# Shift and scale by row products with c in PSUM, u made one 128-channel block at a time, and a reordered last group

### Which function is being tuned?

```
mod = c @ w_mod + b_mod                      # c: 1 x 1024, w_mod: 1024 x 3072
shift, scale, gate = split(mod, 3)
u = layer_norm(x) * (1 + scale) + shift      # x: 1024 x 1024
proj = u @ w_in                              # z, xbc, dt, sc_b, sc_c, sc_x, sc_g
xbc = silu(causal_conv4(xbc));  y = ssd_scan(x, dt, a, B, C)   # 32 heads, 8 groups
y_a = rmsnorm_per_group(y * silu(z)) @ w_branch_a
y_b = (silu(sc_g) * sc_b * causal_conv3(sc_c * sc_x)) @ w_branch_b
g_a, g_b = split(sigmoid(u @ w_gate + b_gate))
out = layer_norm(ALPHA * x + gate * ((g_a * y_a + g_b * y_b) @ w_out)) * ln_g + ln_b
```

### What was edited?

Shift and scale come from a transposed copy of w_mod, made on the host: for each block of 128 channels, one tile of 128 x 1024 for shift and one for scale, channels on partitions. TensorE broadcasts c once into both `ow` banks, and VectorE makes each total with one multiply-and-sum over 1,024 elements that starts from the bias. `mod_sums`, `mod_columns` and `acc_m` are gone. All of x is loaded before any of w_mod. u is made in eight blocks of 128 channels by all 1,024 rows instead of sixteen pieces, through one two-bank PSUM tile; GpSimd makes the low part of the first 512 rows, VectorE that of the second. GpSimd normalises the last chunk of x. Weight unit 2 is rounded after the last block of u, units 3 and 4 behind the first conv tap; before, all three were rounded between pieces of u. In the last group the RMS statistics, the attention matmul and one weight rounding change places, ScalarE waits for the last unit that really held its ring slot, and the gate's modulation steps are spread out singly.

```diff
-    gate_mods = {5: (0, 1), 8: (2, 3), 11: (4, 5), 14: (6, 7), 17: (8,)}
+    gate_mods = {5: (0,), 7: (1,), 8: (2,), 10: (3,), 11: (4,), 13: (5,), 14: (6,), 16: (7,), 17: (8,)}
...
-    jobs += [("P", i), ("yT", g - 1), ("A", g), ("Q", i), ("tap", i), ("hi", ("WA", 2 * g - 1, 0)), ("conv", i),
-             ("rms", g - 1), ("T", i - 1), ("WA", 2 * g - 2), ("GT", 0), ("T", i), ("WA", 2 * g - 1),
+    jobs += [("P", i), ("rms", g - 1), ("yT", g - 1), ("Q", i), ("tap", i), ("conv", i), ("hi", ("WA", 2 * g - 1, 0)),
+             ("T", i - 1), ("WA", 2 * g - 2), ("GT", 0), ("T", i), ("A", g), ("WA", 2 * g - 1),
...
+    def slot_before(n):
+
+        return max(m for m in range(n % RING, n, RING) if m not in whole_units)
...
-    w_sc = place("w_sc", [P, 2, QUARTERS, KT // 2, HALF], at=u_at)
+    w_sc = place("w_sc", [P, 2, KT, D], at=u_at)
...
-    acc_m = place("acc_m", [P, QUARTERS, HALF], at=cv_at + 4096)
+    c_row = place("c_row", [1, D], at=bt_at)
+    b_scale1 = place("b_scale1", [P, KT], at=xw_at + 7488)
...
+    tbs = nc.alloc_psum_tensor("tbs", [P, SEQ], F32)
+    tb = [tbs[:, HALF * k:HALF * (k + 1)] for k in range(2)]
+    ows = nc.alloc_psum_tensor("ows", [P, SEQ], F32)
+    ow = [ows[:, HALF * k:HALF * (k + 1)] for k in range(2)]
...
-    def u_lo(tensor_tensor, eng, p, done, masked):
-
-        f = u_order[p]
-        kt, t = divmod(f, 2)
+    def u_lo(tensor_tensor, eng, kt, t, done, masked):
+
         hs = slice(HALF * t, HALF * (t + 1))
-        tensor_tensor(u2[:, 1, kt, hs], uf[:, p % 2, :], u2[:, 0, kt, hs], ALU.subtract).then_inc(done, 1)
-        eng.wait_ge(done, u_lo_value(f))
+        eng.wait_ge(uhi_s, kt + 1)
+        parts = LO_PARTS if t == 0 else 1
+        for part in range(parts):
+            cs = slice(HALF * t + HALF // parts * part, HALF * t + HALF // parts * (part + 1))
+            last = tensor_tensor(u2[:, 1, kt, cs], uf[:, kt % 2, cs], u2[:, 0, kt, cs], ALU.subtract)
+        last.then_inc(done, 1)
+        eng.wait_ge(done, kt + 1)
         ends = u2[:, :, kt, hs].rearrange("p a (c n) -> p a c n", c=4)[:, :, :, P - HALO:P]
         mask = par[:, MASK + 4 * t:MASK + 4 * t + 4].unsqueeze(2).unsqueeze(1).broadcast_to([P, 2, 4, HALO])
         tensor_tensor(ends, ends, mask, ALU.mult).then_inc(masked, 1)
...
-            def load_quarter(qd):
-                for h in range(2):
-                    sp.dma_start(w_sc[:, h, qd, :, :], w_mod[qd, h]).then_inc(sc_in[2 * qd + h], 16)
+            def load_mod(kt):
+                for a in range(2):
+                    sp.dma_start(w_sc[:, a, kt, :], w_mod[kt, a]).then_inc(sc_in[kt], 16)
 
             sp.dma_start(par[:], par_in).then_inc(par_in_s, 16)
-            load_x(0, CH // 2)
-            load_quarter(0)
+            sp.dma_start(c_row[:], rows_in[0:1, R_C:R_C + D]).then_inc(c_in, 16)
+            load_x(0, CH)
             load_unit(0)
-            load_x(4, 5)
+            load_mod(0)
             load_unit(1)
-            load_x(5, CH)
-            for qd in range(1, QUARTERS):
-                load_quarter(qd)
+            for kt in range(1, KT):
+                load_mod(kt)
...
-                        act.wait_ge(used, n - RING + 1)
+                        act.wait_ge(used, slot_before(n) + 1)
...
+            def u_fill(kt):
+
+                act.wait_ge(x_filled, kt + 1)
+                act.wait_ge(mod_ready, 2 * kt + 2)
+                if kt >= 2:
+                    act.wait_ge(ulo_s, kt - 1)
+                    act.wait_ge(ulo_vec, kt - 1)
+                    act.wait_ge(uwin_s, kt - 1)
+                a_.activation(uf[:, kt % 2, :], tbs[:], ACT.Identity, bias=shift[:, kt:kt + 1],
                               scale=scale1[:, kt:kt + 1]).then_inc(uf_s, 1)
-                act.wait_ge(uf_s, p + 1)
-                a_.copy(u2[:, 0, kt, HALF * t:HALF * (t + 1)], uf[:, p % 2, :]).then_inc(uhi_s, 1)
-                if t:
-                    a_.copy(u_win[:, kt, :], uf[:, p % 2, HALF - WIN:HALF]).then_inc(uwin_s, 1)
+                act.wait_ge(uf_s, kt + 1)
+                a_.copy(u2[:, 0, kt, :], uf[:, kt % 2, :]).then_inc(uhi_s, 1)
+                a_.copy(u_win[:, kt, :], uf[:, kt % 2, SEQ - WIN:SEQ]).then_inc(uwin_s, 1)
...
-            split_hi(1)
-            for p in range(2):
-                u_fill(p)
+            split_hi(0)
             for c in range(CH // 2, X_BY_SCALAR):
                 normalise(c)
-            unit_after = {8: 2, 10: 3, 15: 4}
-            for p in range(2, 2 * KT):
-                u_fill(p)
-                if p in unit_after:
-                    split_hi(unit_after[p])
-                if p == 13:
+            for kt in range(KT):
+                u_fill(kt)
+                if kt == 0:
+                    split_hi(1)
+                if kt == KT - 1:
+                    split_hi(2)
...
+            pool.wait_ge(rstd_s, 2)
+            g_.tensor_scalar(xt[:, CH - 1, :], xt[:, CH - 1, :], rstd[:, CH - 1:CH], shift_x[:, CH - 1:CH], ALU.mult, ALU.add
+                             ).then_inc(xn_pool, 1)
+            split_lo(0)
+            for kt in range(KT):
+                u_lo(g_.tensor_tensor, pool, kt, 0, ulo_s, um_s)
+                if kt == 0:
+                    split_lo(1)
+                if kt == KT - 1:
...
-            def add_mod(qd, k):
-
-                h, j = divmod(k, KT // 2)
-                acc, rows, c_k = acc_m[:, qd, :], w_sc[:, h, qd, j, :], par[:, C_VEC + k:C_VEC + k + 1]
-                if j == 0:
-                    dve.wait_ge(sc_in[2 * qd + h], 16)
-                if k == 0:
-                    v.tensor_scalar(acc, rows, c_k, None, ALU.mult).then_inc(mod_s, 1)
-                else:
-                    dve.wait_ge(mod_s, KT * qd + k)
-                    v.scalar_tensor_tensor(out=acc, in0=rows, scalar=c_k, in1=acc, op0=ALU.mult, op1=ALU.add
-                                           ).then_inc(mod_s, 1)
+            def add_mod(kt):
+
+                dve.wait_ge(sc_in[kt], 32)
+                if kt == 0:
+                    dve.wait_ge(c_bank_s, 1)
+                    dve.wait_ge(b1_s, 1)
+                for a, start, total in ((0, par[:, B_MOD + kt:B_MOD + kt + 1], shift), (1, b_scale1[:, kt:kt + 1], scale1)):
+                    v.tensor_tensor_reduce(out=w_sc[:, a, kt, :], in0=w_sc[:, a, kt, :], in1=ows[:], scale=1.0, scalar=start,
+                                           op0=ALU.mult, op1=ALU.add, accum_out=total[:, kt:kt + 1]).then_inc(mod_ready, 1)
...
-            def mod_columns(qd):
-
-                kts, c0 = slice(QT * qd, QT * (qd + 1)), 2 * QT * qd
-                dve.wait_ge(mod_sum, qd + 1)
-                v.tensor_tensor(shift[:, kts], ow[1][:, c0:c0 + QT], par[:, B_MOD + c0:B_MOD + c0 + QT], ALU.add
-                                ).then_inc(mod_ready, 1)
-                v.scalar_tensor_tensor(out=scale1[:, kts], in0=ow[1][:, c0 + QT:c0 + 2 * QT], scalar=1.0,
-                                       in1=par[:, B_MOD + c0 + QT:B_MOD + c0 + 2 * QT], op0=ALU.add, op1=ALU.add
-                                       ).then_inc(mod_ready, 1)
-
-            for c in range(CH // 2):
+            v.tensor_scalar(b_scale1[:], par[:, B_MOD + KT:B_MOD + 2 * KT], 1.0, None, ALU.add).then_inc(b1_s, 1)
+            for c in range(CH // 2 + 1):
                 x_stats(c)
             x_rstd(0)
-            for k in range(KT):
-                add_mod(0, k)
-            x_stats(CH // 2)
-            mod_columns(0)
             for c in range(CH // 2 + 1, CH):
                 x_stats(c)
             x_rstd(1)
             dve.wait_ge(rstd_s, 2)
-            for c in range(X_BY_SCALAR, CH):
+            for c in range(X_BY_SCALAR, CH - 1):
                 v.tensor_scalar(xt[:, c, :], xt[:, c, :], rstd[:, c:c + 1], shift_x[:, c:c + 1], ALU.mult, ALU.add
                                 ).then_inc(xn_vec, 1)
-            for qd in range(1, QUARTERS):
-                for k in range(KT):
-                    add_mod(qd, k)
-                    if qd > 1 and k == 1:
-                        mod_columns(qd - 1)
-            mod_columns(QUARTERS - 1)
-            for f in u_by_vector:
-                p = u_order.index(f)
-                dve.wait_ge(uhi_s, p + 1)
-                u_lo(v.tensor_tensor, dve, p, ulo_vec, um_vec)
+            for kt in range(KT):
+                add_mod(kt)
+                for m in {0: [0], 1: []}.get(kt, [kt - 1]):
+                    u_lo(v.tensor_tensor, dve, m, 1, ulo_vec, um_vec)
+            u_lo(v.tensor_tensor, dve, KT - 1, 1, ulo_vec, um_vec)
...
+            def x_transposes(kt):
+
+                if kt:
+                    pe.wait_ge(uf_s, kt)
+                for c in range(CH):
+                    if kt == 0 and c % 4 == 0:
+                        pe.wait_ge(xn_act, X_BY_SCALAR if c else CH // 2)
+                    if kt == 0 and c == X_BY_SCALAR:
+                        pe.wait_ge(xn_vec, CH - 1 - X_BY_SCALAR)
+                        pe.wait_ge(xn_pool, 1)
```

(103 more changed lines are left out.)

### What does the profiler show before the change?

One profiled execution on the slowest core, in us unless ns is written; L12 is line 12 of the kernel. 1 busy time (PEld: TensorE's weight loads), 2 busy tenths in 40 slices (PEclk: granted clock), 3 DMA queues, 4 the chain that ended last, 5 costly groups with the idle time before them and its releaser, 6 DMA issues.

```text
span 579.9 us, 7030 instructions; the slowest of 8 cores (565.3 to 579.9 us)
## 1 busy us (share of the span) xinstructions
PE 526.5 (91%) x2588; PEld 429.9 (74%) x2588; DVE 270.6 (47%) x401; ACT 237.1 (41%) x309; POOL 309.9 (53%) x425
## 2 busy tenths in 40 slices
PE   0358998999999999999988999999999999998984
PEld 0346767888888888888867888888788888886541
DVE  3789556531454155335435244644243416325324
ACT  0635848543244343634234234432633263353200
POOL 1455870567257746964673149416921585483401
PEclk9998998999999999999997999999999999999988
DMA  7996040384217533564272054314341333346770
GB/s 231 342 341 229 1 146 10 136 303 132 110 37 227 189 129 109 152 240 169 111 249 77 4 180 141 133 59 159 109 146 37 145 132 106 97 141 252 232 276 36
DMA packets 25187, 87.79 MB, mean 151 GB/s; under 512 B 2753, under 2 KB 3009, under 8 KB 24130
## 3 DMA queue, kind: packets, MB, share of 16 engines
q1 hardware_dynamic: 25154, 87.35, 44.5%
HBM read 86.81 MB, written 0.52 MB: 151 GB/s over the span
## 4 chain that ended last, share of the span: by engine, by line
PE 59%; DVE 11%; DMA 10%; POOL 9%; issue 5%; ACT 4%; SPq 1%; DVEq 0%; POOLq 0%; ACTq 0%
PE pair L1072 9%; PE pair L1074 9%; PE pair L1073 9%; PE ow L1224 7%; POOL w_lo L666 7%; DMA raw<-w_units 5%; DVE acc_m L759 4%; PE tb L1257 4%; PE ow L1072 4%; PE ow L1074 4%; PE ow L1073 4%; PE ow L1097 3%; DMA xt<-x 3%; PE tb L1214 3%; DVE cv L874 3%
## 5 line engine op out<-in xcount | busy, mean ns | idle before, releaser
L666 POOL TENSOR_TENSOR w_lo<-raw,w_hi 128x256 fp32r<-128x256 f32 x336 | 245.6, 766 | 195.9 <-ACT w_hi L509 195.9
L1072 PE MATMUL pair<-u,w_hi 128*128 128x512 f32 x384 | 155.4, 405 | 10.3 <-issue 7.9
L1074 PE MATMUL pair<-u,w_lo 128*128 128x512 f32 x384 | 151.9, 396 | 0.0
L1073 PE MATMUL pair<-u,w_hi 128*128 128x512 f32 x384 | 151.7, 395 | 0.0
L509 ACT CAST w_hi<-raw 128x1024 fp32r<-128x1024 f32 x85 | 86.6, 1044 | 63.3 <-DMA raw<-w_units 63.0
L874 DVE SCALAR_TENSOR_TENSOR cv<-pair,par,cv 128x1023 f32<-128x1023 f32 (+2 forms) x72 | 92.1, 1279 | 29.6 <-ACT cv L573 27.9
L1072 PEld LDWEIGHTS pair<-u,w_hi 128*128 128x128 f32 x384 | 73.4, 191 | 26.4 <-issue 12.2
L1074 PEld LDWEIGHTS pair<-u,w_lo 128*128 128x128 f32 x384 | 73.1, 190 | 15.8
L1073 PEld LDWEIGHTS pair<-u,w_hi 128*128 128x128 f32 x384 | 73.4, 191 | 14.4 <-issue 0.2
L901 DVE TENSOR_TENSOR xw<-tb,wdec 128x512 f32<-128x512 f32 x32 | 21.1, 687 | 101.6 <-PE tb L1214 101.5
L579 ACT ACTIVATE cv<-cv 128x1024 f32<-128x1024 f32 x24 | 25.5, 1061 | 81.8 <-DVE cv L874 81.7
(11 more groups left out here) (173 smaller groups left out, 602.0 us busy)
## 6 DMA issues: line engine op xcount, KB each, us to landing
raw<-w_units SPq DMA_DIRECT2D x92, 512.0 KB, 4.0
w_win<-w_windows SPq DMA_DIRECT2D x24, 512.0 KB, 5.2
w_sc<-w_mod SPq DMA_DIRECT2D x8, 1024.0 KB, 24.7
raw_tail<-w_units SPq DMA_DIRECT2D x12, 512.0 KB, 5.9
xt<-x SPq DMA_DIRECT2D x8, 512.0 KB, 13.8
wm<-w_mod_gate SPq DMA_DIRECT2D x8, 512.0 KB, 7.5
bg_row<-rows SPq DMA_DIRECT2D x3, 256.0 KB, 5.4
x_own<-x SPq DMA_DIRECT2D x1, 512.0 KB, 6.4
```

Source lines behind the costliest of these rows:

```text
L666: last = g_.tensor_tensor(lo_unit(n)[:, j, cs], raw_unit(n)[:, j, cs], hi_unit(n)[:, j, cs], ALU.subtract)
L1072: mm(bank, s_hi, m_hi, start=start, stop=False)
L1073: mm(bank, s_hi, m_lo, start=False, stop=False)
L1074: return mm(bank, s_lo, m_hi, start=False, stop=stop)
```

### How long did it take before?

| what | value |
|---|---|
| median of 3 runs | 577.35 us (577.08 to 643.85) |
| profiled execution | 581.86 us |
| its span, slowest core (core 2) | 579.9 us; the others 565.3 to 575.5 |
| PE / DVE / ACT / POOL busy | 91% / 47% / 41% / 53% of the span |
| PE busy, 0 to 30, 30 to 40, 40 to 50, 50 to 60 us | 5.61, 6.72, 6.34, 9.55 us |
| DMA engines' busy share, 10 to 50 us | 0.99 to 1.01, at 327 to 351 GB/s |
| mean granted TensorE clock | 0.981 on core 2, 0.980 to 0.992 over the cores |

### What was expected?

TensorE is busy 91% of the span, so time is won only where it waits, at the front. Sum: 577.35 - 11 (front) + 3 (given back) - 1 (late order) = 568.4, stated as 569 us, range 562 to 577.

### What happened to the run time?

Run time went down by 0.99%.

The changed kernel takes 571.99 us (median of 6 runs) against 577.47 us before: a ratio of 0.9901, 95% interval 0.9884 to 0.9917, so 5.5 us faster. One of the six runs on either side (601.75 and 643.85 us) fell in a slower state of the chip, which the ratio leaves out. Where the time moved is seen best by a few marks in the program, read for each of the eight cores of one profiled execution; the table has the median over the cores, in us from the start of the span.

What follows compares the result with a forecast made beforehand.

Steps and rivals of the forecast that it cites:

- the front 11 us shorter: Front, up to the first dt matmuls: eight blocks and the last block's tail end near 63 us, 11 earlier.
- 3 us given back behind it: Behind the front: weight units 3 and 4 rounded only there lengthen the wait before the dt transposes by about 3 us.
- 1 us won by the late order: Last group: the late order removes about 1 us of waiting for the group's root.
- a product with c in PSUM costs 1.28 us: Front, VectorE: products read c from PSUM as conv taps do, so 1.28 us each, beside GpSimd or not.
- The way to a slower kernel: Front: products meet GpSimd, 3.2 us each, 8.2 a block; time about 596 us; slower by over 2% given 0.08.
- VectorE at 4.4 us a block: Front, each block of u: 2 x 1.28 for products plus 1.16 + 0.61 for low part and mask.
- statistics that waited until 22.9 us: Old kernel's front: VectorE's 28 accumulation steps begin behind statistics that waited for x until 22.9 us.

Runs made afterwards that it cites:

- the three other kernels with this front: New front alone (574.88 us); changed kernel with the late order undone (570.59 us); changed kernel with the group-6 root behind the last gate block (568.12 us).

### Why the total came out near and its terms did not

The forecast was 569 us as the sum of three terms: the front 11 us shorter, 3 us given back behind it, and 1 us won by the late order. The kernel took 571.99 us against 577.47, inside the range of 562 to 577. That it came within 3 us was luck: the total hides a front gain of half the size, a loss behind it that was too small, a gain that was not one, and a cause that was not in the sum at all.

**Main cause of the measured time: the gate's modulation steps, which the forecast did not price.** With the kernel before changed in this one line (steps singly and not in pairs), the time was 572.55 us, ratio 0.9906 (0.9875 to 0.9937). The new front alone, without that line and without the late order, took 574.88 us, ratio 0.9960 (0.9938 to 0.9982). With front and spread steps together and the late order undone it was 570.59 us, ratio 0.9897 (0.9873 to 0.9921). By the medians the front is worth 2.0 us on top of the spread steps and the late order costs 1.4, but these intervals overlap; that the spread steps alone give what the whole change gives does not hang on that. In the old kernel a pair of steps held the in-order load queue 4.2 us near 285 us (core 5); ScalarE waited 7.2 us for the weight unit behind it, TensorE idled 3.1 us and then ran 7 us at 0.51 of its clock. Every core idled there, 1.8 to 4.8 us, though not every one lost its clock: core 7 idled 3.1 us too and kept it. With single steps seven cores had no such idle time and the eighth 0.6 us. That spreading removes the stall is shown; that the queue is the link is read from these waits and was not tried by itself.

**That a product with c in PSUM costs 1.28 us, whatever GpSimd does: right.** It took 1.264 to 1.281 us in all sixteen cases. The way to a slower kernel, products of 3.2 us beside GpSimd, did not happen. The Trainium skill, "Trainium Architecture — The Big Picture", section "What this means for kernel authors", says that VectorE and GpSimd share a port pair of SBUF and lock each other out of it. The trace fits: accumulation steps with both inputs in SBUF took 0.74 to 1.88 us in the old kernel, products with one input in PSUM never varied by more than 0.02.

**"Eight blocks of u end near 63 us, 11 earlier", with VectorE at 4.4 us a block: half of it.** The first dt matmul came at 67.7 us (median over the cores) against 73.7, so 6.0 us. On core 5, where it was 69.46, the missing 6.5 us are three parts. The first pair of products was ready at 27.3 us and not 25.5, as its rows of w_mod landed at 24.7. The blocks took 4.58 us each from 27.27 to 59.36 and not 4.4, and VectorE was not what set it: its part was 3.7 us (two products 1.2 us apart, a low part of 0.69 and a mask of 0.60), and the loop ran from ScalarE's scaling over its rounding (1.05 us), GpSimd's low part (1.93) and mask, and twelve matmuls to the transposes of the block after next. The largest part, 3.4 us, was the tail of the last block, 10.1 us from ScalarE's start on it to the dt matmuls where the sum had 6.7. GpSimd's last mask took 1.19 us, beside a subtraction of VectorE, where 0.24 was usual; TensorE idled 2.56 us, which that mask ended, and ran the last twelve matmuls mostly at half clock, 4.4 us and not 2.8. The forecast also put the old kernel's accumulation steps behind statistics that waited until 22.9 us; the first quarter of them had started at 16.3 us, on core 2, and only the other three came behind.

**"3 us given back", because weight units 2 to 4 are rounded late: the mechanism was right, the size too small.** From the first dt matmul to the first conv transposes the cores took 20.3 us before and 25.7 after (medians of their own stretches), 5.4 us more; the three other kernels with this front took 3.4 to 4.2 us more. The wait ahead of the dt transposes was sized about right: 3.0 us more (17.1 against 14.1), and 1.8 to 2.6 in the three others. What the sum left out is the clock behind the idle time, another 2.2 us from the dt transposes to the first conv transposes (8.4 against 6.2) and 1.6 in the three others. On core 5, after 4.0 us of idle time, TensorE's granted clock was 0.52 over the next 7 us, and matmuls started 0.43 us apart instead of 0.23. Rounding weight units 2 and 3 behind blocks 5 and 6 of u and unit 4 behind block 7 removed both: with that one edit to the changed kernel the first conv transposes came at 86.3 us and the kernel took 566.57 us. So late rounding took back most or all of the front's gain. It is shown as well that the place matters: one block earlier ScalarE stood up to 4.33 us at a unit that had not landed, and the kernel took 570.60 us.

**"The late order removes about 1 us": no gain.** With the last group's old order put back the kernel took 570.59 us, 1.4 less by the medians, but the two ratios overlap (0.9873 to 0.9921 and 0.9884 to 0.9917), and from the first conv transposes to the end of the span the cores took 472.8 us against 473.0. What the order saved and what it added cancel as far as is shown. The waits that it was said to remove were real (1.1 us for a partial sum, 1.3 us for a conv tile), but it also set the root of group 6 ahead of GpSimd's low parts of the last gate block, and there GpSimd waited 5.1 us for ScalarE's sum of squares, and TensorE 3.0 us in three places for the low parts. With only the root moved behind them those waits shrank to 0.4 us and the kernel took 568.12 us, 3.9 less, with a ratio of 0.9855 (0.9828 to 0.9882) that just no longer overlaps that of the change. The waits account for 2.4 to 3.0 us of the 3.9; the rest is not shown to be the root's. The forecast had followed the engine that would start sooner and not the work in line behind the new wait.

### What carries over to other kernels?

Price every edit of a job list, the smallest too: in an in-order queue the wait that an edit moves stops all that stands behind it, here weight loads behind the slots of the gate's weights (the kernel was 5.1 us faster with single steps) and low parts behind a root (2.4 to 3.0 us of waits). A stage that ends earlier is worth only what the next stage can take up: put the work that the next stage needs (here three roundings) into the old stage's idle time, but behind the landing of its data. And expect matmuls at half clock behind an idle gap of TensorE: on core 5 they cost another 1.6 us behind a gap of 2.56 us and 3.0 us behind one of 4.0. Last, before a difference between two marks is put down to an edit, look how much the mark varies between kernels that are the same up to it: here by 2.5 us.

### What did the runs show of the hardware that was not expected?

- TensorE's granted clock fell behind gaps of quite different lengths. At the end of the front the five cores that had idled 2.2 to 2.6 us were granted 0.57 to 0.71 from 65 to 69 us, and the three whose longest gap was 1.7 to 1.9 us (1, 2 and 7) kept the full clock. But in the kernel before, near 298 us, cores 5 and 7 both idled 3.1 us; over the next 7 us core 5 was granted 0.51 and core 7 the full clock. So the length of the gap alone doesn't tell. Where the clock fell, core 5 took 4.4 us for twelve matmuls instead of 2.8 (gap 2.56 us), and 9.3 us from the dt transposes to the first conv transposes instead of 6.3 (gap 4.0 us).
- GpSimd slowed where VectorE worked beside it with both inputs in SBUF, and not beside the products. Its mask of 128 x 32 elements took 0.24 us in the first seven blocks, beside a product or an idle VectorE, and 1.18 to 1.19 us in the last one on all eight cores; there it began 0.12 us behind the start of a subtraction of VectorE that took 1.21. Each of its low parts is made in two pieces of 256 columns: on core 5 the first, which started with VectorE's own low part, took 1.24 us, the second, beside a product, 0.72. Together they are the 1.93 us in the loop through the blocks.
- The result of a product is read out by an instruction of its own of 0.07 to 0.08 us, and two products in a row start 1.2 us apart though each lasts 1.27.
